# Attention stage of a two-part encoder: weights kept in bf16 and loaded by SyncE, shorter diagonal transposes, three projection banks, products a tick later, casts on ScalarE

### What is the reference?

```python
def stick_breaking(q, k, v):      # strictly causal; 8 heads of 128; blocks of 128 queries
    z = einsum('bthd,bshd->bhts', qb, kb) * scale
    log_beta = where(causal, log_sigmoid(z), -inf)
    log_1m = where(causal, log_sigmoid(-z), 0.0)
    suffix = cumsum(log_1m, axis=3, reverse=True) - log_1m
    a = exp(log_beta + suffix)
    return einsum('bhts,bshd->bthd', a, vb)
...
for i in layers:                  # attention layers: j = i - 2
    hn = rmsnorm(h, norm_g[i])
    q, gate = split(hn @ b_w_in[j])
    o = stick_breaking(q, k_sh, v_sh)
    h = h + (o * silu(gate)) @ b_w_out[j]
    h = h + sigmoid(h @ ple_gate_w[i]) * (p[i] @ ple_w[i])
return rmsnorm(h, final_g)
```

### Which lines change?

Five things change, all but the first in the attention part alone.

1. Weights of the attention layers. During the gMLP phases GpSimd issues 40 DMAs (`convert`, ten per phase) that copy the 40 units of fp32 weights of the attention layers to bf16 in a scratch tensor `wb` in HBM. The 160 loads of the attention phases read `wb` and are issued by SyncE, at the head of their tick, ahead of that tick's transpose in SyncE's program; SyncE now makes the wait for the slot.
2. Transposes. On the diagonal block the second pair (query blocks 2 and 3) is transposed as two DMAs of 256 and 128 columns in place of one of 1024. There are 64 such pairs among 320.
3. Banks. The score ring has four banks in place of five, o has bank 4, the pieces have three banks (5, 6, 7).
4. Products. The sums of `out` stand two ticks behind their matmuls, the products of `g` and `pin` and GpSimd's addition to the stream three. The sigmoid of `gate` has two buffers in place of one (`SIGE`), so that the one of row block d waits for the addition of d-2.
5. Casts. `cast` stands two ticks behind `out` and is ScalarE's.

```diff
-Z_RING = 5
+Z_RING = 4
+O_BANK = 4
+N_PROJ = 3
...
         elif k == "cast":
-            lo = after(("out", b, x[2]), 1)
+            lo = after(("out", b, x[2]), 2)
         elif k == "gate":
             lo = max(lo, after(("cast", b, 7), 1))
-            if x[2]:
-                lo = max(lo, after(("pin", b, x[2] - 1), 2))
+            if x[2] > 1:
+                lo = max(lo, after(("pin", b, x[2] - 2), 3))
...
-            bank_free[n_item[0] % 2] = t + (2 if x[0] in ("g", "pin", "out") else 1)
+            bank_free[n_item[0] % N_PROJ] = t + (3 if x[0] in ("g", "pin") else 2 if x[0] == "out" else 1)
...
     # scalar_program
                 elif k == "gate":
                     d = x[2]
                     act.wait_ge(*at("bgate_acc", b, d))
-                    if last_gate:
-                        act.wait_ge(*at("bh_ple", *last_gate))
-                    act.activation(out=SIGE, in_=PS[bank_of[x]][:, :], func=AF.Sigmoid).then_inc(*done("bsig_made", b, d))
-                    last_gate = (b, d)
+                    if b * 8 + d >= 2:
+                        act.wait_ge(*at("bh_ple", (b * 8 + d - 2) // 8, (d - 2) % 8))
+                    act.activation(out=SIGE[d % 2], in_=PS[bank_of[x]][:, :], func=AF.Sigmoid).then_inc(*done("bsig_made", b, d))
...
             for x in tk["pieces"]:
                 if x[0] == "sq":
                     square(x[1], x[2])
+                elif x[0] == "cast":
+                    b, d = x[1], x[2]
+                    act.wait_ge(*at("bh_out", b, d))
+                    act.copy(out=HTB[:, b % 2, d, :], in_=H3[:, d, group(b) * 512:(group(b) + 1) * 512]) \
+                        .then_inc(*done("bcast_made", b, d))
...
     # gpsimd_program
+        def convert(i):
+            u = widx["QG", 2] + i
+            pool.dma_start(out=wb_d[i * 128:(i + 1) * 128, :], in_=wts_d[u * 128:(u + 1) * 128, :]) \
+                .then_inc(*done("wb", i, by=16))
...
                 if n % 2 == 1:
                     load_next("WUG")
+                if n % 3 == 2:
+                    convert(p * 10 + n // 3)
...
-            while todo and todo[0]["tick"] <= i:
-                load(todo.pop(0))
...
     # sync_program
-            sp.dma_start_transpose(out=AT_HALF[n % AT_RING][m % 2], in_=AA_PAIR[m % AA_PAIRS]) \
-                .then_inc(*done(at_sem(m), n, by=16))
+            if units[2 * m]["diag"] and m % 2 == 1:
+                for ii in (2, 3):
+                    sp.dma_start_transpose(out=AT4[n % AT_RING][:, ii, ii:4, :],
+                                           in_=AA[(4 * n + ii) % (2 * AA_PAIRS)][:, ii * 128:512]) \
+                        .then_inc(*done(at_sem(m), n, by=16))
+            else:
+                sp.dma_start_transpose(out=AT_HALF[n % AT_RING][m % 2], in_=AA_PAIR[m % AA_PAIRS]) \
+                    .then_inc(*done(at_sem(m), n, by=16))
...
+        def load(w):
+            if w["before"] is not None:
+                sp.wait_ge(*released(w["before"]))
+            i, n = w["unit"] - widx["QG", 2], 1280 if w["key"][0] == "PL" else 2048
+            sp.dma_start(out=slot_ap[w["slot"]][:, 0:n], in_=wb_d[i * 128:(i + 1) * 128, 0:n]) \
+                .then_inc(*done(f"bring{w['slot']}", w["key"], by=16))
...
         for i, tk in enumerate(ticks):
             u = tk["u"]
+            while todo and todo[0]["tick"] <= i:
+                load(todo.pop(0))
             if u is not None and 0 <= u < n_u and u % 2 == 1:
                 turn(u // 2)
```

More of the change, by code:

```diff
@@ L560, in weights @@
         def weights(key):
-            pe.wait_ge(*at(f"ring{slot_of[key]}", key))
+            pe.wait_ge(*at(f"ring{slot_of[key]}" if key[1] == "a" else f"bring{slot_of[key]}", key))
             return slot_ap[slot_of[key]]
@@ L732, in values @@
             x = units[4 * n]
-            ob = 5
+            ob = O_BANK
             if x["first"] and kbs[0] == 3:
@@ L1131, in vector_program @@
             for x in (ticks[i - 1]["pieces"] if i >= 1 else []):
+                if x[0] == "ms":
+                    mean(x[1], bank_of[x])
+            for x in (ticks[i - 2]["pieces"] if i >= 2 else []):
                 if x[0] == "out":
@@ L1136, in vector_program @@
                     dve.tensor_tensor(out=hv, in0=hv, in1=PS[bank_of[x]][:, :], op=ALU.add).then_inc(*done("bh_out", b, d))
-                elif x[0] == "ms":
-                    mean(x[1], bank_of[x])
-            for x in (ticks[i - 2]["pieces"] if i >= 2 else []):
+            for x in (ticks[i - 3]["pieces"] if i >= 3 else []):
                 if x[0] == "g":
@@ L1151, in vector_program @@
                     dve.wait_ge(*at("bpin_acc", b, d))
-                    dve.tensor_tensor(out=SIGE, in0=SIGE, in1=PS[bank_of[x]][:, :], op=ALU.mult) \
+                    dve.tensor_tensor(out=SIGE[d % 2], in0=SIGE[d % 2], in1=PS[bank_of[x]][:, :], op=ALU.mult) \
                         .then_inc(*done("bmul_made", b, d))
-            for x in (ticks[i - 3]["pieces"] if i >= 3 else []):
-                if x[0] == "ms":
+                elif x[0] == "ms":
                     diagonal(x[1])
             for x in tk["pieces"]:
[L1158 to L1163, removed]
+                if x[0] == "hn":
                     normalise(x[1], x[2])
@@ L1231, in norm_bit @@
                 inverse_root(x[1])
-        todo = list(wplan)
+        todo = [w for w in wplan if w["key"][1] == "a"]
         def load_next(name):
-            if todo and todo[0]["key"][1] == "a":
+            if todo:
                 load(todo.pop(0))
@@ L1276, in gpsimd_program @@
                     load_next("WVV")
-        assert todo[0]["key"][1] != "a"
+        assert not todo
         def whole(u):
@@ L1317, in gpsimd_program @@
             for x in (ticks[i - 2]["pieces"] if i >= 2 else []):
+                if x[0] == "ms":
+                    inverse_root(x[1])
+            for x in (ticks[i - 3]["pieces"] if i >= 3 else []):
                 if x[0] == "pin":
@@ L1321, in gpsimd_program @@
                     pool.wait_ge(*at("bmul_made", b, d))
-                    pool.tensor_tensor(out=hv, in0=hv, in1=SIGE, op=ALU.add).then_inc(*done("bh_ple", b, d))
-                elif x[0] == "ms":
-                    inverse_root(x[1])
+                    pool.tensor_tensor(out=hv, in0=hv, in1=SIGE[d % 2], op=ALU.add).then_inc(*done("bh_ple", b, d))
             for x in (ticks[i - 1]["pieces"] if i >= 1 else []):
@@ L1363, in store @@
                 .then_inc(*done("y", g, k, by=16))
+        def load(w):
[4 more added lines that the diff above has]
+                .then_inc(*done(f"bring{w['slot']}", w["key"], by=16))
+        todo = [w for w in wplan if w["key"][1] != "a"]
+        sp.wait_ge(*at("wb", n_wb - 1))
         for i, tk in enumerate(ticks):
             u = tk["u"]
+            while todo and todo[0]["tick"] <= i:
+                load(todo.pop(0))
             if u is not None and 0 <= u < n_u and u % 2 == 1:
                 turn(u // 2)
-            for x in tk["pieces"]:
+            for x in (ticks[i - 1]["pieces"] if i >= 1 else []):
                 if x[0] == "hn" and x[1] >= NF0:
```

25 lines of the change are left out of this document (13 added, 12 removed).

### What did one profiled run look like?

The page is one execution under the profiler, slowest core; times in us unless marked ns, Lnnn a source line. Parts: engine busy times, 40 slices in busy tenths (PEclk is TensorE's granted clock), DMA queues, the critical chain, the costliest instruction groups (busy, mean ns, idle before and its releaser), DMA issues.

```text
span 2617.5 us, 36404 instructions; the slowest of 8 cores (2581.7 to 2617.5 us)
## 1 busy us (share of the span) xinstructions
PE 2118.8 (81%) x9460; PEld 926.8 (35%) x9460; DVE 1637.3 (63%) x2236; ACT 808.7 (31%) x1530; POOL 1120.1 (43%) x1512
## 2 busy tenths in 40 slices
PE   0899999999999999999966686777877677586764
PEld 0344444444444444444422232232332232132321
DVE  0377456845575457643378887766688786776553
ACT  1233033302331134213244433333243343333321
POOL 2132002201220013003277777665577676675563
PEclk9999999999999999999977788787988788788887
DMA  7244444445344533444368689897968879999883
GB/s 178 43 71 70 66 77 79 73 74 84 65 81 73 81 69 69 81 68 70 67 110 137 114 118 131 131 138 113 156 114 140 122 120 126 122 126 131 144 145 95
DMA packets 399989, 266.50 MB, mean 102 GB/s; under 512 B 344752, under 2 KB 347056, under 8 KB 399792
## 3 DMA queue, kind: packets, MB, share of 16 engines
q0 software_dynamic: 52080, 162.22, 39.7%
q1 hardware_dynamic: 347712, 101.95, 24.8%
HBM read 334.03 MB, written 8.39 MB: 131 GB/s over the span
## 4 chain that ended last, share of the span: by engine, by line
PE 59%; DMA 11%; DVE 9%; issue 8%; POOL 7%; ACT 4%; SPq 2%; DVEq 0%; POOLq 0%; ACTq 0%
PE ps L603 9%; PE ps L656 8%; PE ps L633 7%; PE ps L639 7%; PE ps L764 6%; DMA AT_ALL<-HTO 5%; PE ps L669 4%; PE ps L774 4%; DMA AT_ALL<-MISC 4%; POOL SQQ L1221 3%; PE ps L743 2%; PE ps L784 2%; POOL HTO L1301 2%; PE ps L725 2%; SPq L1357 2%
## 5 line engine op out<-in xcount | busy, mean ns | idle before, releaser
L1194 POOL DMA_DIRECT2D RING<-wts x336 | 187.3, 558 | 929.2 <-PE ps L656 218.0
L1301 POOL TENSOR_TENSOR HTO<-BP 128x512 bf16<-128x512 f32 (+1 forms) x480 | 440.2, 923 | 228.0 <-DVE BP L1100 88.0
L904 ACT ACTIVATE ps<-ps 128x512 f32<-128x512 f32 (+3 forms) x640 | 307.1, 516 | 207.4 <-PE ps L725 206.6
L1103 DVE TENSOR_TENSOR_SCAN BP<-ps,BP,CST 128x512 f32<-128x512 f32 x256 | 313.6, 1263 | 44.7 <-ACT ps L904 27.5
L725 PE MATMUL ps<-XK,MISC 128*128 128x512 bf16 (+3 forms) x640 | 227.1, 382 | 136.9 <-DVE BP L1103 51.1
L743 PE MATMUL ps<-AT_ALL,GV 128*128 128x512 bf16 (+3 forms) x640 | 199.5, 399 | 143.8 <-DMA AT_ALL<-HTO 73.8
L1221 POOL TENSOR_TENSOR SQQ<-SQQ 128x512 f32<-128x512 f32 x168 | 221.6, 1319 | 196.2 <-ACT SQQ L836 195.7
L764 PE MATMUL ps<-HTA,RING 128*128 128x512 bf16 x1024 | 287.9, 436 | 10.2 <-DVE HTA L963 5.4
L656 PE MATMUL ps<-XK,RING 128*128 128x512 bf16 x1024 | 229.8, 387 | 11.6 <-DVE XK L1041 11.6
L1100 DVE TENSOR_TENSOR_SCAN BP<-ps,CST 128x512 f32<-128x512 f32 (+3 forms) x256 | 199.1, 807 | 50.2 <-ACT ps L904 47.0
L836 ACT ACTIVATE SQQ<-H 128x512 f32<-128x512 f32 x192 | 120.1, 629 | 211.1 <-POOL SQQ L1221 192.3
(11 more groups left out here) (88 smaller groups left out, 3108.6 us busy)
## 6 DMA issues: line engine op xcount, KB each, us to landing
RING<-wts POOLq DMA_DIRECT2D x240, 512.0 KB, 6.1
RING<-wts POOLq DMA_DIRECT2D x96, 320.0 KB, 5.2
H<-x SPq DMA_DIRECT2D x32, 256.0 KB, 12.5
y<-H SPq DMA_DIRECT2D x32, 256.0 KB, 4.6
AT_ALL<-HTO SPq DMA_TRANSPOSE x240, 4.2
SQQ<-pT POOLq DMA_DIRECT2D x4, 512.0 KB, 8.7
WP<-pT POOLq DMA_DIRECT2D x8, 256.0 KB, 9.8
AT_ALL<-MISC SPq DMA_TRANSPOSE x80, 4.4
```

Of the source, the lines that this page charges most:

```text
L904: act.activation(out=z, in_=z, func=AF.Sigmoid, scale=-float(SCALE)).then_inc(*done("sn_made", u))
L1103: dve.tensor_tensor_scan(out=P3[:, ii, 0:512][:, ::-1], data0=PS[u % Z_RING][:, :], data1=MASK, initial=P3[:, ii, 512:513], op0=ALU.mult, ...
L1194: pool.dma_start(out=slot_ap[w["slot"]][:, 0:n], in_=wts_d[u * 128:(u + 1) * 128, 0:n]) \
L1301: pool.tensor_tensor(out=AA[u % (2 * AA_PAIRS)][:, c0:], in0=before, in1=left, op=ALU.subtract).then_inc(*done("a_made", u))
```

### How long did it take before?

| | us |
|---|---|
| median of 3 runs | 2629.42 (2627.54 to 2640.84) |
| the profiled execution's own time | 2618.53 |
| its span on the slowest core (core 3 of 8) | 2617.5 |
| spans of the 8 cores | 2581.7 to 2617.5 |
| attention part on core 3 (from 1307 us on) | 1310 |

### Faster or slower?

New time over old: 0.957, so faster.

The changed kernel takes 2520.97 us, median of 4 runs (2518.66 to 2521.95); the kernel before, beside it on the same chip, 2631.53. The ratio is 0.957, with a 95% interval of 0.955 to 0.960: 111 us less, where 150 were predicted. The profiled execution took 2521.4 us, its slowest core (core 1) 2520.3. The times of the experiments further down are medians of the runs in which both dies kept one clock.

The account below looks back on a forecast made before the run. No engine fills the attention part; engines wait for each other, transposes slowed by loads on the same DMA engines. Terms sum to -150 us: 2468.5 from 2618.5, 2480 by the median; range 2395 to 2600.

Parts of the forecast that it names:

- Transposes, issuing, SyncE's waits, conversions: Transposes in attention landing sooner 100 us off, GpSimd's issuing 5 off, SyncE's slot waits 8 on, gMLP-phase conversions 3 on.
- Sigmoid buffers: ScalarE's gate sigmoid in the attention part: a second buffer takes 15 us off, between 0 and 108.
- Products a tick later: VectorE's waits at products and sums: one tick covers most of each; 40 us off, between 0 and 166.
- the third that was named: Sign for the products: waits at the three VectorE lines under a third of 166 us.
- Casts: 64 casts moved from VectorE to ScalarE in the attention part: 16 us off, ScalarE's queue 8 on.
- Banks and larger ticks: TensorE one tick less ahead with four score banks, 16 more ticks of 16 or 18 matmuls: 15 us on.
- The upper bound of 80: Banks and larger ticks cost up to 80 us if each added tick stalls for its whole length.
- Tail: Last 86.9 us: gates no longer wait for the one sigmoid buffer, 8 us off.
- taken back: Transposes land in time, but bank ring and larger ticks cost 80 us or casts 40: 2575 us, chance 0.16.
- No relief: Transposes wait in one queue behind whole loads, 136.3 us stay; -50 at most: 2570 to 2629 us, chance 0.07.
- slower: SyncE's waits at loads delay transposes: 120 us on and the 100 of the first term lost, 2700 us, chance 0.10.
- the 100 named as a refutation: Attention part: the prediction is wrong if scans wait for sigmoids by 100 us more than before.

Follow-up runs that it names:

- run 5: The changed kernel with its banks (four for scores, three for pieces) but the distances of sums, products and casts as before the change: 2491.2 us, ratio 0.941.
- run 1: The kernel before with only the loads changed (weights converted once to bf16, 160 loads issued by SyncE): 2498.5 us.
- run 3: The changed kernel with the 160 bf16 loads issued by GpSimd in place of SyncE: 2536.6 us, ratio 0.964.
- run 8: The changed kernel with five score banks, two banks of pieces, the distances of before, and the casts back on VectorE: 2483.6 us, ratio 0.941.
- run 9: The changed kernel, its plan starting no piece (but a q) in a tick that would then hold more than 10 matmuls of pieces: 2490.2 us, ratio 0.946.
- run 11: The changed kernel with its four score and three piece banks, the distances of before, and the limit of 10 matmuls a tick: 2488.6 us, ratio 0.945.
- run 4: The changed kernel with five score banks, two banks of pieces and the distances of before: 2470.4 us, ratio 0.939.
- run 10: The changed kernel with five score banks, two banks of pieces, the distances of before, and the limit of 10 matmuls a tick: 2460.1 us, ratio 0.934.
- Run 2: The kernel before with the loads changed and four score banks in place of five, nothing else: 2541.7 us.

### Why the prediction came out as it did

The steps from kernel to kernel, each a difference of two measured times: 2631.5 before; 2498.5 with the loads; 2541.7 with four score banks; 2491.2 with the third bank for pieces, two sigmoid buffers, casts on ScalarE and trims (run 5 is that kernel); 2521.0 with the later distances. So -133 + 43 - 51 + 30 = -111 us. On the median core the same steps are -112 + 41 - 47 + 29 = -89 us. Nearly all of the other 22 us came with the loads: on the chip of run 1 the first core and the last lie 35 to 63 us apart in the kernel before, and 8 to 10 us in run 1. The time is the slowest core's, and the sum, worked out from the waits of one core, had no term for this spread. Held against the terms of the sum:

- **Transposes, issuing, SyncE's waits, conversions (-100 - 5 + 8 + 3 = -94): -133.** The mechanism was right and the size too small: GpSimd's 53.8 us of waiting for transposes and the spread of the cores were not in it. Trims, which the sum counted in, gave nothing. The move from GpSimd to SyncE was priced at 3 us on (-5 + 8) and is worth 16 off (run 3), although SyncE waits 198 us for slots in the changed kernel.
- **Sigmoid buffers (-15): about -15** (run 8 against run 1, on different chips, trims counted at nothing).
- **Products a tick later (-40): this step failed.** By themselves they are worth 0 with four score banks (runs 9 and 11), as the wait moved to the scans; through the plan they cost 30 (run 5 against the changed kernel). The three waits fell to 58.9 us, close to the third that was named, and no time was won by it. The prediction said that one tick covers most of each wait; it did not ask what stands next in VectorE's queue.
- **Casts (-16 + 8 = -8): -13 to -21.** Whether the gain on VectorE was larger or the cost in ScalarE's queue smaller than counted was not separated. ScalarE is busy 37 us more, as said.
- **Banks and larger ticks (+15): +51 to +58, the term that was mis-sized most.** The fifth score bank is worth 43 us alone, and trading it for a third bank of pieces costs 21 to 28 (runs 4 and 5, 10 and 11), so that the third bank gives back some 15 to 22. The bursts are the other 30, which are the cost booked above under the distances, as it takes both the later distances and the third bank to make them. The sum charged the smaller ring only at the 16 added ticks of 16 or 18 matmuls, with three scans in hand against 18 matmuls of 3.6 to 4.6 us. Run 2 has none of these ticks and loses 43 us, 10 of them in phase 0. At the large ticks it left out that TensorE also waits for the pieces' banks and then runs at a lower clock, as the stretch at 1721 us shows. The upper bound of 80 held.
- **Tail (-8): -4.6.**

That the time came within the range is in part luck: the loads gave 39 us more than counted, which covers much of the 70 us between the -40 of the products and their +30.

Of the rivals, "taken back" named the right place, at 2575 us: the transposes did land in time, and the bank ring and larger ticks cost most of their bound. Its time did not come out because the loads gave 39 us more than counted and the casts cost nothing. "No relief" and "slower" are excluded by the landings, 3.1 us at the median with whole loads in the same queue.

What was named as visible came for the most part: DMA share 0.60 to 0.69 in phases 1, 2, 5 and 6; transposes at 3.1 us median; 512 KB loads landing in 3.9 us; clock 0.87 in the attention part; no loss in the gMLP phases. The scans' wait for a sigmoid was to stay, and grew by 81 us, short of the 100 named as a refutation.

Three things stay open. The third bank of pieces was never run by itself with five score banks, as there are eight banks and o needs one. The later distances were run with four score banks alone; with five, where scans wait less (66.5 us in run 10), they may be worth something. And the share of the halved bytes and that of the missing cast were not told apart.

### What carries over to other kernels?

Here a buffer that lets the engine in front run ahead was worth more than a buffer behind it; before taking one away, read how often that engine waits for it (here 135 us of scores waiting for scans before the change). Where an engine waits at a product, ask what stands next in its queue: if its supplier is late as a whole, moving the product only moves the wait. And when distances in a plan change, look at how the plan then bunches its work: a limit of ten matmuls a tick gave back 31 us here.

### What did the hardware show beside that?

- Transposes of 256 and 128 columns hold SyncE as long as one of 1024, at a median of 1196 against 1218 ns in phase 1, and land in 2.7 against 3.1 us:

```profile
L1367 SPq DMA_TRANSPOSE AT_ALL<-HTO x8: 1152/1196/1580, 1511.5 to 1626.6; - x8
...
DMA to landing us min/median/max: 2.3/2.7/8.1
```

- A queue's share of the DMA engines grows with what the other queue does beside it. In phase 2 the transposes' queue took 54.3% of 130.2 us for 8.29 MB, that is 70.7 us, and in run 3 33.7% of 125.4 us for 7.16 MB, 42.3 us: 14% fewer bytes, 40% less time. In phase 0 of the kernel before, with few loads, it was 52.8% of 180.5 us for 16.26 MB: 5.9 us a MB, as in run 3, and 8.5 in phase 2.
